# A 31-tap depthwise convolution on TensorE: 128x32 weight tiles over four shifted copies in place of 64x64 tiles

## The diff under test

The 128 rows of a convolution tile now hold four taps by 32 channels: weight `CV` has, for each of 8 blocks of 32 channels and each q of 0 to 7, a 128x32 tile with taps 4q to 4q+3. The moving data is `X4`: for each block of 32 channels four copies of the GLU output, shifted by 0 to 3 tokens, which 16 DMAs (step `X4`) write for one half of the channels. The four blocks of a half go to four column groups of the array and to the four quadrants of one PSUM bank; 32 matmuls replace 62, and there is no second part to add (`cva` goes). The sample history arrives in the new layout from the host (`scX`), and four small DMAs (`XS4`) add its newest row. The convolution of the first half runs behind V pair 1 (of 0 to 3 or 4), that of the second half and all LayerNorm sums behind V pair 3; both stood ahead of the V chunks. `lnr`, `lna` and `lns` are planned behind V pair 3 instead of V pair 1, and `lnr` waits for the variances of all groups. The bf16 copy for LayerNorm moves from ScalarE (`cbq`) to VectorE (`cbc`). One weight load per layer and stream goes. The scheduler looks farther ahead, over norm steps apart from the others.

```diff
             elif kind == "CV":
-                w = inp["c_conv_w"][l][:, i * 128:(i + 1) * 128]
+                w = inp["c_conv_w"][l]
                 for p in range(128):
-                    o[p, (p % 64):1984:64] = w[:, p]
+                    j, c = divmod(p, 32)
+                    for k in range(j, 31, 4):
+                        for cb in range(8):
+                            o[p, (((cb // 4) * 8 + k // 4) * 4 + cb % 4) * 32 + c] = w[k, cb * 32 + c]
...
+        for ch in range(2):
+            P.put("sp", P.clock + 1.0 + 9.0 * ch, ("X4", ph, ch))
+            if s == 0:
+                P.put("sp", P.clock + 1.1 + 9.0 * ch, ("XS4", ph, ch))
...
+        def conv(ch):
+            for g, (c0, n, _, npr, nsa) in enumerate(G):
                 st = ("CV", ph, g, ch)
-                for h in range(2):
-                    bank(st + (h,), late, ("cva", ph, g, ch))
-                P.weight(l, ("CV", ch), s, st)
-                te = P.pe(st, 16 * mm_us(npr) + (0.6 if nsa else 0.0))
+                bank(st, late, ("cvi", ph, g, ch))
+                P.weight(l, ("CV", 0), s, st)
+                te = P.pe(st, 8 * mm_us(npr) + (0.6 if nsa else 0.0))
                 P.put("act", te + 0.05, ("cvi", ph, g, ch))
-                P.put("dve", te + 0.15, ("cva", ph, g, ch))
-                P.put("act", te + 0.85, ("cbq", ph, g, ch))
-            if g:
-                stats(g - 1)
+                if ch:
+                    for c in range(2):
+                        P.put("act", te + 0.85 + 0.01 * c, ("cbq", ph, g, c))
+                        P.put("dve", te + 0.95 + 0.01 * c, ("cbc", ph, g, c))
...
             if pi == 1:
-                tl = P.clock + 1.0
+                conv(0)
+            if pi == 3:
+                conv(1)
+                for g in range(len(G)):
+                    stats(g)
+                if s == 0:
+                    P.put("act", P.clock, ("pad", ph))
+                tl = P.clock + 4.0
...
             elif kind == "CV":
-                for h in range(2):
-                    pe.wait_ge(*P.before[st + (h,)])
-                weight_ready(pe, l, ("CV", ch), s)
-                pe.wait_ge(("glu", ph, g, ch))
...
+                pe.wait_ge(*P.before[st])
+                weight_ready(pe, l, ("CV", 0), s)
+                pe.wait_ge(("X4", ph, ch))
                 if nsa:
-                    pe.wait_ge(("hist2", l))
+                    pe.wait_ge(("XS4", ph, ch))
                 for lo, hi in ((0, npr),) + (((npr, n),) if nsa else ()):
-                    for k in range(0, 31, 2):
-                        for hi_, h in enumerate((0, 64)):
-                            for j, kk in ((h, k), (64 - h, k + 1)):
-                                if kk < 31:
-                                    rhs = FCX[ch][h:h + 64, t0 + kk:t0 + kk + npr] if lo == 0 else FCS[h:h + 64, ch, kk, :]
-                                    ins = mm(pbank(st + (hi_,), lo, hi, j, j + 64), W[h:h + 64, kk * 64:kk * 64 + 64], rhs, start=kk < 2, stop=kk > 28)
+                    for q in range(8):
+                        for b in range(4):
+                            rhs = X4[s][:, b, t0 + 4 * q:t0 + 4 * q + npr] if lo == 0 else FCS[:, ch * 4 + b, q, :]
+                            ins = mm(pbank(st, lo, hi, 32 * b, 32 * b + 32), wtile(l, ("CV", 0), s, ((ch * 8 + q) * 4 + b) * 32, 32), rhs, start=q == 0, stop=q == 7)
                 ins.then_inc(inc, 1)
...
-                for hi_, h in enumerate((0, 64)):
-                    ins = eng.activation(out=CB(s, g, ch, h, h + 64), in_=pbank(("CV", ph, g, ch, hi_), 0, n, h, h + 64), func=AF.Identity,
-                                         bias=vec(l, V_CCB + ch, h, h + 64), scale=0.5)
-                ins.then_inc(inc, 1)
+                eng.activation(out=CB(s, g, ch), in_=pbank(("CV", ph, g, ch), 0, n), func=AF.Identity, bias=vec(l, V_CCB + ch), scale=0.5).then_inc(inc, 1)
             elif kind == "cbq":
...
-                act.wait_ge(("cva", ph, g, ch))
-                eng.activation(out=T[:, 0:n], in_=CB(s, g, ch), func=AF.Copy)
+                act.wait_ge(("cvi", ph, g, ch))
                 eng.activation(out=T[:, 512:512 + n], in_=CB(s, g, ch), func=AF.Square).then_inc(inc, 1)
...
-                act.wait_ge(("lnv", ph, g))
+                act.wait_ge(*[("lnv", ph, q) for q in range(len(GROUPS[s]))])
...
-            elif kind == "cva":
+            elif kind == "cbc":
...
-                for hi_, h in enumerate((0, 64)):
-                    c = CB(s, g, ch, h, h + 64)
-                    ins = stt(out=c, in0=pbank(("CV", ph, g, ch, hi_), 0, n, 64 - h, 128 - h), scalar=0.5, in1=c, op0=ALU.mult, op1=ALU.add)
-                ins.then_inc(inc, 1)
+                T = TM[buf["cbq", ph, g, ch]][:].bitcast(BF16)
+                dve.wait_ge(("cbq", ph, g, ch))
+                eng.tensor_copy(out=T[:, 0:n], in_=CB(s, g, ch)).then_inc(inc, 1)
...
+            elif kind == "X4":
+                ph, ch = st[1:]
+                l, name, s = ph
+                sp.wait_ge(*[("glu", ph, g, ch) for g in range(len(GROUPS[s]))])
+                if s == 0:
+                    sp.wait_ge(("pads", l))
+                else:
+                    sp.wait_ge(("pad", (l, "I", 0)), ("padA", l))
+                    sp.wait_ge(*[("lns", (l, "I", 0), g, c) for g in range(len(GROUPS[0])) for c in range(2)])
+                if ch:
+                    sp.wait_ge(*[("CV", ph, g, 0) for g in range(len(GROUPS[s]))])
+                for j in range(4):
+                    for b in range(4):
+                        eng.dma_start(out=X4[s][32 * j:32 * j + 32, b, :], in_=FCX[ch][32 * b:32 * b + 32, j:j + 1052]).then_inc(sems["d_x4"], 16)
+            elif kind == "XS4":
+                ph, ch = st[1:]
+                sp.wait_ge(("glu", ph, 1, ch), ("hist2", ph[0]))
+                for b in range(4):
+                    eng.dma_start(out=FCS[64:96, 4 * ch + b, 7, :], in_=GS[32 * b:32 * b + 32, ch * NS:ch * NS + NS]).then_inc(sems["d_xs4"], 16)
```

More of the change, by code:

```diff
@@ L61 @@
 WKEYS = ([("U1", j) for j in range(JC)] + [("D1", i) for i in range(11)] + [("C", c) for c in range(2)] +
-         [("A", i) for i in range(3)] + [("CV", c) for c in range(2)] + [("V", i) for i in range(2)] +
+         [("A", i) for i in range(3)] + [("CV", 0)] + [("V", i) for i in range(2)] +
          [("UU", i) for i in range(2)] + [("DA", 0)] + [("O", i) for i in range(4)] +
@@ L687 @@
 FLOAT = ("ST", "SX", "SY", "LS")
+NORM_KINDS = ("LY", "t", "xa", "xq", "xf", "LX", "h")
 def step_us(e, st):
@@ L696, in step_us @@
         if kind in ("CV", "DA"):
-            return (16 if kind == "CV" else 3) * mm_us(npr) + ((1.2 if kind == "CV" else 0.2) if nsa else 0.0)
+            return (8 if kind == "CV" else 3) * mm_us(npr) + ((0.6 if kind == "CV" else 0.2) if nsa else 0.0)
         if kind == "SP":
@@ L767, in arrange @@
                 continue
-            window = []
+            window, seen = [], [0, 0]
             for st in left[e]:
@@ L772, in arrange @@
                         continue
-                window.append(st)
-                if len(window) >= (1 if e == "sp" else 14):
+                norm = st[0] in NORM_KINDS
+                seen[norm] += 1
+                if seen[norm] <= 14:
+                    window.append(st)
+                if e == "sp" and seen[0] >= 5 or seen[0] >= 14 and (seen[1] >= 14 or seen[0] >= 60):
                     break
@@ L796, in arrange @@
                 pick = cand + (e,)
-        assert pick is not None, {e: [(y, [z for z in pending[y] if z not in end and z not in landed]) for y in x[:3]] for e, x in left.items()}
+        assert pick is not None, {e: [(y, [z for z in pending[y] if z not in end and z not in landed]) for y in x[:8]] for e, x in left.items()}
         _, st, t, e = pick
@@ L815, in arrange @@
         elif e == "sp":
-            landed[st] = t + 2.2
+            landed[st] = t + (11.0 if st[0] == "X4" else 4.0 if st[0] == "XS4" else 2.2)
         order[e].append(st)
@@ L911, in build_program @@
     sc = din("sc", [L, NS, 30, 256])
-    scT = din("scT", [L, 256, 30, NS])
+    scX = din("scX", [L, 128, 1024])
     Wd = din("W", [L * NW, 128, SLOT])
@@ L1032, in MIX @@
         return HID[:, o + lo:o + (n if hi is None else hi)]
-    FCX = [HID[:, 16512 + 1054 * ch:16512 + 1054 * (ch + 1)] for ch in range(2)]
-    CH = HID[:, 18620:19644].bitcast(F32)
-    FCS = HID[:, 19644:20636].rearrange("p (c k s) -> p c k s", c=2, k=31)
+    FCX = [HID[:, 16512 + 1056 * ch:16512 + 1056 * (ch + 1)] for ch in range(2)]
+    X4 = [HID[:, o:o + 4208].rearrange("p (b t) -> p b t", b=4) for o in (2080, 10368)]
+    GS = HID[:, 22720:22720 + 2 * NS]
+    CH = HID[:, 18624:19648].bitcast(F32)
+    FCS = HID[:, 19648:20672].rearrange("p (b q s) -> p b q s", b=8, q=8)
     SHB = SH[:].bitcast(BF16)
@@ L1146, in number @@
             count["bbc", l] = ("d_bbc", 16 * (l + 1))
-            count["hist", l] = ("d_hist", 64 * (l + 1))
```

(19 more changed lines are left out.)

28 lines of the change are left out of this document (7 added, 21 removed).

## The computation

```python
def trunk_layer(x, p, hist_a, hist_c, lw):
    x = x + 0.5 * rms_norm(swiglu(rms_norm(x, f1_pre), f1_wg, f1_wu, f1_wd), f1_post)
    h = rms_norm(x, m_pre)
    z = h @ w_in                                           # (N, T, D_IN)
    a_val, a_c, a_b, b_u, b_v, c_val, c_gate = jnp.split(z, SPLITS, axis=-1)
    ...                                                    # y_a: conv3; y_b: chunked gating
    # group C: 256 channels, 31 taps
    fc = jnp.concatenate([hist_c, c_val * jax.nn.sigmoid(c_gate)], axis=1)  # (N, 30+T, 256)
    y_c = jax.nn.silu(layer_norm(depthwise_causal_conv(fc, c_cw) + c_cb, c_lng, c_lnb))
    mix = jnp.concatenate([y_a, y_b, y_c], axis=-1) @ w_out
    x = x + rms_norm(mix, m_post)
    ...
```

## The kernel as it stood

| what | value |
|---|---|
| measured, median of 3 | 2587.65 us (2585.11 to 2685.94) |
| profiled execution: its own time | 2589.79 us |
| profiled execution: span of the slowest core | 2588.0 us (cores 2576.9 to 2588.0) |
| TensorE busy | 2497.6 us (97%) |
| VectorE busy | 1135.6 us (44%) |
| ScalarE busy | 1088.5 us (42%) |
| GpSimd busy | 677.2 us (26%) |
| granted TensorE clock, mean of each core | 0.991 to 0.993 |
| DMA | 212.25 MB, 82 GB/s in the mean |

### One profiled run, no edit

How to read it: one execution, slowest core, us unless ns; L and a number is a source line. 1 busy time by engine, 2 the same in 40 slices (tenths; PEclk the granted TensorE clock), 3 DMA queues, 4 the chain that set the end, 5 groups by cost and what they waited for, 6 DMA issues and landing times.

```text
span 2588.0 us, 45635 instructions; the slowest of 8 cores (2576.9 to 2588.0 us)
## 1 busy us (share of the span) xinstructions
PE 2497.6 (97%) x15396; PEld 1397.5 (54%) x15396; DVE 1135.6 (44%) x2386; ACT 1088.5 (42%) x1989; POOL 677.2 (26%) x877
## 2 busy tenths in 40 slices
PE   7999999989999999999999999999899999999995
PEld 4666444555456664445566554445554666544543
DVE  3421721278773216226532654116776621442456
ACT  5312611386762126135422543127586512431344
POOL 1000400265550004013300431005546300310232
PEclk9999999999999999999999999999999999999998
DMA  9543444425345434455445544443335544444632
GB/s 198 96 89 67 81 77 71 81 44 86 55 83 91 78 69 82 74 86 94 78 79 83 109 82 78 79 70 63 67 66 75 90 74 73 75 82 74 133 65 82
DMA packets 66657, 212.25 MB, mean 82 GB/s; under 512 B 9952, under 2 KB 14976, under 8 KB 66400
## 3 DMA queue, kind: packets, MB, share of 16 engines
q0 software_dynamic: 53136, 189.84, 43.7%
q1 hardware_dynamic: 13296, 19.50, 2.6%
HBM read 390.47 MB, written 9.63 MB: 155 GB/s over the span
## 4 chain that ended last, share of the span: by engine, by line
PE 87%; ACT 3%; DVE 3%; issue 3%; DMA 2%; POOL 1%; SPq 0%; DVEq 0%; ACTq 0%; POOLq 0%
PE PS L1191 46%; PE PS L1201 23%; PE PS L1342 4%; PE PS L1331 4%; PE PS L1242 3%; PE PS L1290 2%; PE PS L1264 2%; DMA XS<-xG 1%; ACT L1365 1%; PE PS L1282 1%; PE PS L1352 1%; DVE HS L1652 1%; DMA HID<-ROWS 0%; PE PS L1225 0%; POOL HID L1826 0%
## 5 line engine op out<-in xcount | busy, mean ns | idle before, releaser
L1191 PE MATMUL PS<-HS,RING 128*128 128x512 bf16 (+2 forms) x7040 | 1240.0, 338 | 9.9 <-ACT TM L1385 5.4
L1191 PEld LDWEIGHTS PS<-HS,RING 128*128 128x128 bf16 x7040 | 688.3, 98 | 554.0 <-issue 18.0
L1201 PE MATMUL PS<-HID,RING 128*128 128x512 bf16 (+2 forms) x3520 | 617.8, 338 | 0.0
L1850 POOL DMA_DIRECT2D RING<-W x356 | 193.9, 545 | 1494.2 <-PE PS L1191 908.9
L1599 DVE TENSOR_TENSOR HID<-TM,PS 128x512 bf16<-128x512 f32 (+2 forms) x440 | 256.3, 584 | 693.4 <-PE PS L1191 681.5
L1385 ACT ACTIVATE TM<-PS 128x512 f32<-128x512 f32 (+2 forms) x440 | 225.5, 515 | 747.6 <-PE PS L1191 745.9
L1201 PEld LDWEIGHTS PS<-HID,RING 128*128 128x128 bf16 x3520 | 344.4, 98 | 269.7
L1858 POOL TENSOR_TENSOR XS<-XS,TB 128x512 f32<-128x512 f32 (+2 forms) x300 | 309.1, 1045 | 260.3 <-DVE TB L1627 257.3
L1610 DVE TENSOR_TENSOR PS<-SQY,PS 128x512 f32<-128x512 bf16 (+2 forms) x180 | 106.4, 591 | 384.3 <-ACT SQY L1396 383.5
L1396 ACT ACTIVATE SQY<-PS 128x512 bf16<-128x512 f32 (+2 forms) x210 | 108.1, 516 | 393.6 <-PE PS L1201 370.2
L1652 DVE SCALAR_TENSOR_TENSOR HS<-XS,VECT,PS 128x512 bf16<-128x512 f32 (+2 forms) x320 | 188.2, 639 | 45.1 <-ACT PS L1418 44.8
(11 more groups left out here) (119 smaller groups left out, 1530.4 us busy)
## 6 DMA issues: line engine op xcount, KB each, us to landing
RING<-W POOLq DMA_DIRECT2D x356, 512.0 KB, 5.2
XS<-xG SPq DMA_DIRECT2D x12, 512.0 KB, 11.0
yG<-XS SPq DMA_DIRECT2D x16, 256.0 KB
yG<-XS SPq DMA_DIRECT2D x24, 128.0 KB
RING<-pG POOLq DMA_DIRECT2D x3, 520.0 KB, 5.9
XS<-xG SPq DMA_DIRECT2D x4, 272.0 KB, 8.3
yG<-XS SPq DMA_DIRECT2D x8, 136.0 KB
XS<-xG SPq DMA_DIRECT2D x4, 256.0 KB, 10.8
```

Of the source, the lines that this page charges most:

```text
L1191: ins = mm(pbank(st, 0, n), wtile(l, (name, j), s, (0 if kind == "Ug" else 1024) + k * 128), Hk(s, g, k), start=k == 0, stop=k == KC - 1)
L1201: ins = mm(pbank(st, 0, n), wtile(l, (name, u // 16), s, (u % 16) * 128), HJ(s, g, j), start=j == 0, stop=j == JC - 1)
L1850: eng.dma_start(out=dst[:, 0:SLOT], in_=Wd[l * NW + WPOS[key]]).then_inc(sem, 16)
```

## On the chip

Run time went up by 0.55%.

| | before | changed |
|---|---|---|
| median, us | 2587.18 | 2601.39 (2598.35 to 2602.15) |
| ratio to before, 95% interval | | 1.0055 (1.0043 to 1.0068) |
| profiled execution: its own time, us | 2589.79 | 2602.15 |
| span of its slowest core, us | 2588.0 | 2600.6 |
| mean granted TensorE clock of the cores | 0.991 to 0.993 | 0.980 to 0.985 |

The change made the kernel 14 us slower, where 30 us less had been predicted. In some executions of any of these kernels the cores of one die or of both take longer at a lower clock; the ratios leave such executions out, the medians do not.

What follows compares the result with a forecast made beforehand. The prediction took TensorE, busy for 97% of the span, to set the end. Sum: 2587.65 - 29 - 1.5 (weights) - 4 (shorter waits) + 4 (new short waits) = 2557 us, range 2543 to 2582.

Steps and rivals of the forecast that it cites:

- The step on the weights: Long convolution on TensorE: 32 matmuls of 128x32, four at once, save about 1.8 us a pass; -29 and -1.5 us.
- the feared case: Convolution: the four column tiles do not overlap, 7.0 us a pass, giving 2642 us; slower by over 2% got 0.03.
- The step on shorter waits through less work for ScalarE and VectorE: Waits before the convolution and its statistics partly go, with fewer VectorE additions, ScalarE evictions and a copy less: -4 us.
- the three waits that it cited: Waits given as before the convolution and its statistics, 2.0, 1.4 and 2.1 us, said to partly go.
- The step on the copies: SyncE's queue: 16 copies per half take some 11 us with landing; about 15 us of V chunks and A blocks just cover.
- the term of 4 us for short waits at the copies and at the LayerNorm chain: Shifted copies, and LayerNorm chain nearer the O projection behind 20 to 27 us of TensorE work: short waits add 4 us.

## Review

### Why the prediction missed: the convolution got as short as forecast, but its new place cost 47 us

**The main cause.** The changed kernel is 14 us slower because the long convolution and its LayerNorm sums moved from a place where waiting was cheap to one among and behind the V chunks. With 128x32 weights and no shifted copies at all (the matmuls read tiles that are ready, so the convolution's values are not the reference's), the kernel took 2550.0 us with the convolution right behind the C projections, and 2597.4 us with its first half behind the second pair of V chunks and its second half and the sums behind the fourth: 47 us for the place. With the old 64x64 weights the same move cost 7 us (2594.1 to 2601.5 us). All four had the same scheduler. The narrow weights bring 44 us in the old place and 4 us in the new one. The move is one bundle: the halves come one after the other and not group by group, the sums stand in one block, and the reciprocal roots wait for all groups. These parts were not priced one by one.

**The step on the weights held.** The prediction took a convolution pass from 3.64 us for 512 columns to about 1.8 us, 30.5 us in all. Two passes, 64 narrow matmuls, now take 3.64 us, and busy time fell from 62.4 to 30.6 us, so the four column tiles do run at once; the feared case, 7.0 us a pass, did not come. The Trainium skill says in "TensorEngine Tiling (Array Packing)", Tiling Modes, that different tiles can load weights and multiply in parallel. The trace agrees: 64 matmuls of 512 columns in 3.64 us are 57 ns each.

**The step on shorter waits through less work for ScalarE and VectorE held only in the old place.** The prediction gave it 4 us beside 30.5 for the weights, 34.5 in all. One of the three waits that it cited, 2.1 us, stands ahead of a V chunk, and neither ahead of the convolution nor of its sums. With nothing changed but the weights and the evictions and additions that went with them, under the old scheduler, the kernel took 2553 us, 34 us less than before: the two terms together came out as forecast, from 31.6 us less in the convolution, 10.6 us less idle time and 5.4 us more in the other matmuls (36.8 us by the spans of the profiled executions). Under the new scheduler idle time fell by 12.4 us (93.6 to 81.2). In the new place the same weights raised it by 15.4 us (99.8 to 115.2).

**The step on the copies held.** It forecast some 11 us for 16 copies and just enough cover. Their issue took 10.4 us, where 8 had been forecast, and the landing 2.8, and TensorE waited 1.9 us for them in the whole kernel. Copies made and waited for, or not made at all, is no difference that shows: 2596.6 us with them and 2597.4 us without, both with the bf16 copy on ScalarE. But their 13 us for each half is what asks for cover, and it is the reason for the place.

**The step that failed is the term of 4 us for short waits at the copies and at the LayerNorm chain.** The prediction counted 20 to 27 us of TensorE work behind the last sums, took the chain to be covered by it, and added 4 us. The copies were waited for 1.9 us. Measured, the place costs 47 us with these weights. Its parts are read from the 128x32 pair: TensorE's idle time rose by 34.0 us (81.2 to 115.2), the matmuls outside the convolution took 18.9 us longer (2432.8 to 2451.7), and the convolution 1.8 us less. What the step overlooked:

- Work behind the sums covers the chain only if TensorE can get at it. In the changed kernel the next V chunk needs a PSUM bank that the sums hold until VectorE has the variances, and UU's next block needs ScalarE to evict the one before, while ScalarE makes reciprocal roots and silu steps with table loads between them. The rows name these waits: 18.1 us at the sums (before 2.5), 15.1 us at UU (0.1), 7.3 us at the spatial products (2.0). Stream 1's UU stage of layer 0 took 29.4 us and before 17.3 us, with 1.8 us of the sums' matmuls more in it.
- Among the V chunks the squares for the sums share four work buffers with V results, which are held until GpSimd has normalized them. The trace shows ScalarE's square waiting for GpSimd 7.9 us in all; before, it never did:

```profile
ACT TM L1478 <- POOL SH L1834: 7.9, 3, 3.6
```

- Idle stretches cost a second time, by the clock. Behind 14 us with nothing but short sums, eight 512-column matmuls took 3.57 us instead of 1.89, at a granted clock of 0.50, which is 1.2 GHz and not 2.4; the granted clock is 0.91 and 0.94 in stream 0's two stages of the 128x32 kernel in the new place, 1.00 in both in the old place. No term of the prediction stood for this.

**Why the narrow weights make the place dear is only in part known.** On one core the move added 31.6 us of idle time with the narrow weights and 1.5 us with the 64x64 ones. Stream 0's UU stage lost 10 us with either. The difference lies in stream 0's stages up to UU (14.0 us more with the narrow weights, 8.4 us less with the others) and in stream 1's UU stage (14.4 against 4.7). One reading is that a pass of 3.6 us over one group used to cover the eviction and the square of the group before, and a pass of 1.8 us does not. It fits the sums, where the narrow weights raise the idle time from 0.9 to 6.8 us in the old place and from 10.0 to 16.7 in the new one. But that is 6 to 7 us in either place, so it does not explain why the new place is the dearer one for them, and it was not tried by itself. The Trainium skill warns in "TensorEngine Tiling (Array Packing)", Performance Considerations: "Tiling speeds up TensorE but not PSUM evacuation". What the trace shows is close to that: with the weights alone changed in the old place, the convolution's time halved (62.2 to 32.3 us), and TensorE waited 6.0 us at the sums for the squares, which ScalarE makes after it has evicted the convolution.

**What the rivals were worth.** The bf16 copy on VectorE costs 3 to 5 us, hardly clear of the noise: with it back on ScalarE the kernel took 2596.6 us. It looked like the culprit, as 15.4 us of the waits bear its name, but moved to ScalarE the wait was still 15.0 us. The scheduler by itself costs 6 us with the 64x64 weights (2594.1 us) and nothing with the narrow ones in the old place (2550 us with it, 2553 without). With the second half one pair sooner the UU stages fell by 28.6 us and the stages ahead of them rose by 26.4, time 2601.4 us; with the second half one pair sooner and the sums spread over the pair behind it 2603.6 us. In both, 7 to 10 us of waits for the shifted copies came back. With the sums taken over data that is ready (so that LayerNorm's values are not the reference's) 2589.5 us, so their wait is worth 11 to 12 us, almost all in stream 1; in stream 0 the wait moved to the variance that frees a bank.

**What stays open.** Some 12 of the 47 us are tied to the wait at the sums. How the rest is shared between PSUM banks, the four work buffers, and ScalarE's LayerNorm steps in the UU stage was read from waits only. No run had more work buffers, and none had the shifted copies with the convolution in the old place, so what a correct kernel would take there is not known: the 44 us were measured without copies to wait for.

### What to carry to other kernels

Matmuls that get shorter in the middle of a chain of other engines are worth their time only where something else covers that chain; price the new place by the steps that stand between the last matmul and the release of the next bank, and not by how much TensorE work follows. Before moving a block to hide a transfer, compare the block's own chain with the transfer, both for the same stretch: here the place cost 47 us in four mixers, 12 us in each, and what it hid was 13 us of copies for each half, two halves in a mixer. The two are of one size, so the move could not be taken to be nearly free. When a wait carries the name of one step, move that step and see whether the wait only changes its name.

### What was not expected of the hardware

The clock's share: the unchanged matmuls of the changed kernel took 17.5 us longer, more than half of what the new weights saved, at a mean granted clock that fell only from 0.992 to 0.984 (slowest core of each). And small VectorE steps can be long beside GpSimd: a multiplication of 128x8 elements that takes 0.17 us elsewhere took 1.75 us and ended together with GpSimd's addition of two 128x512 tiles, ahead of a copy that TensorE waited for. That the one held up the other is a reading of these two rows, and no run shows it:

```profile
562.04 1.75 DVE L1746 SCALAR_TENSOR_TENSOR RS<-T,RS 128x8 f32<-128x8 f32 x1
...
562.48 1.28 POOL L1866 TENSOR_TENSOR XS<-XS,TB 128x512 f32<-128x512 f32 x1
```
